# Activation sums one per step, and down-weight sums in five pieces over nine steps, in a hybrid encoder layer

## The edit

Three things change in the gate and up steps. The five activation sums of a group are formed in five consecutive steps, not in three (2, 2, 1), and SyncE's store of them moves two steps on. The down-weight sums, which were two operations of 1024 columns and one of 512, become five of 512, in steps 0, 1, 3, 4 and 5 of a cycle that is nine steps long, not ten; their store is issued in three parts. And SyncE looks at the down-weight load and stores of a step before the gate or up load and the activation store of that step, not after them.

```diff
--- before.py
+++ after.py
@@ -102,7 +102,7 @@
 
 
 DOWN = (4, 2, 5, 7, 1, 6, 3)
-WD_EVERY = 10
+WD_EVERY = 9
 WD_SLOT = {5: 0, 2: 1, 6: 2, 7: 3, 1: 4}
 DOWN_TARGETS = {m: [(c, 0.5 * sign) for c, sign in COPIES.get(m, ())]
                 + [(c, 0.5 if op == ALU.add else -0.5) for c, op in ADDS.get(m, ())] for m in PRODUCTS}
@@ -596,18 +596,21 @@
                 if j == 0:
                     sp.wait_ge(s_n, 2 * DC)
                 if j >= 2:
-                    sp.wait_ge(s_wd_out, 32 * (j - 1))
+                    sp.wait_ge(s_wd_out, 48 * (j - 1))
                 sp.dma_start(wd_raw[j % 2][:], t["w1_down"][j]).then_inc(s_wd_in[j % 2], 16)
 
-            def wd_store(j):
-
-                sp.wait_ge(s_wd_sum, 3 * (j + 1))
-                sp.dma_start(wd_dram[j, :, 0:4, :], wd_sum[:]).then_inc(s_wd_out, 16)
-                sp.dma_start(wd_dram[j, :, 4, :], wd_raw[j % 2][:, 0, 0:512]).then_inc(s_wd_out, 16)
+            def wd_store(j, x):
+
+                sp.wait_ge(s_wd_sum, 5 * j + (2, 4, 5)[x])
+                if x < 2:
+                    src, of = wd_sum[:, 2 * x:2 * x + 2, :], slice(2 * x, 2 * x + 2)
+                    sp.dma_start(wd_dram[j, :, of, :], src).then_inc(s_wd_out, 16)
+                else:
+                    sp.dma_start(wd_dram[j, :, 4, :], wd_raw[j % 2][:, 0, 0:512]).then_inc(s_wd_out, 16)
 
             def h_again(parts):
 
-                sp.wait_ge(s_wd_out, 32 * GROUPS)
+                sp.wait_ge(s_wd_out, 48 * GROUPS)
                 for i in parts:
                     of = slice(2 * i, 2 * i + 2)
                     sp.dma_start(h[:, of, :], x_cols[:, of, :]).then_inc(s_h, 16)
@@ -639,17 +642,19 @@
             next_load(2)
             next_load(3)
             for s in range(14, LAST):
+                j, x = divmod(s - 14, WD_EVERY)
+                if x == 0 and j < GROUPS:
+                    wd_load(j)
+                for part, at in enumerate((22, 25, 26)):
+                    i, x = divmod(s - at, WD_EVERY)
+                    if x == 0 and 0 <= i < GROUPS:
+                        wd_store(i, part)
                 k, x = divmod(s + 10, len(PRODUCTS))
                 if x == 0 and 4 <= k < len(LOADS):
                     next_load(k)
-                g, x = divmod(s - 19, 2 * len(PRODUCTS))
+                g, x = divmod(s - 21, 2 * len(PRODUCTS))
                 if x == 0 and 0 <= g < GROUPS:
                     store(g)
-                j, x = divmod(s - 14, WD_EVERY)
-                if x == 0 and j < GROUPS:
-                    wd_load(j)
-                if x == 8 and j < GROUPS:
-                    wd_store(j)
             sp.wait_ge(s_const, 16 * N_CONST)
             h_again(range(KH - 1))
             sp.wait_ge(s_mm, LAST + 2)
@@ -1659,9 +1664,8 @@
                     after = s - LAST_OF[g, 1]
                     if after in (1, 2):
                         hidden(g, after - 1)
-                    if after in (3, 4, 5):
-                        for m in ((4, 7), (1, 6), (3,))[after - 3]:
-                            hidden_sum(g, m)
+                    if after in (3, 4, 5, 6, 7):
+                        hidden_sum(g, (4, 7, 1, 6, 3)[after - 3])
                 if s == LAST + 9:
                     hidden_low(0)
                     down_low(0)
@@ -1969,13 +1973,14 @@
                 if x == 0:
                     pool.wait_ge(s_wd_in[j % 2], D_IN0 + 16 * (j // 2 + 1))
                     if j:
-                        pool.wait_ge(s_wd_out, 32 * j)
-                    pool.tensor_tensor(wd_sum[:, 0:2, :], wd[:, 0, :].rearrange("p (a n) -> p a n", a=2),
-                                       wd[:, 1, :].rearrange("p (a n) -> p a n", a=2), ALU.add).then_inc(s_wd_sum, 1)
-                elif x == 1:
-                    pool.tensor_tensor(wd_sum[:, 2:4, :], wd[:, :, 0:512], wd[:, :, 512:], ALU.subtract).then_inc(s_wd_sum, 1)
+                        pool.wait_ge(s_wd_out, 48 * j)
+                half = wd[:, :, 512 * (x % 2):512 * (x % 2 + 1)]
+                if x < 2:
+                    pool.tensor_tensor(wd_sum[:, x, :], half[:, 0, :], half[:, 1, :], ALU.add).then_inc(s_wd_sum, 1)
+                elif x < 4:
+                    pool.tensor_tensor(wd_sum[:, x, :], wd[:, x - 2, 0:512], wd[:, x - 2, 512:], ALU.subtract).then_inc(s_wd_sum, 1)
                 else:
-                    pool.wait_ge(s_wd_sum, 3 * j + 2)
+                    pool.wait_ge(s_wd_sum, 5 * j + 4)
                     pool.tensor_tensor(wd[:, 0, 0:512], wd[:, 0, 0:512], wd[:, 1, 512:], ALU.add).then_inc(s_wd_sum, 1)
 
             w_sums(0)
@@ -1994,8 +1999,8 @@
             for s in range(14, len(STEPS)):
                 w_sums(s)
                 j, x = divmod(s - 20, WD_EVERY)
-                if 0 <= j < GROUPS and x in (0, 2, 4):
-                    wd_sums(j, x // 2)
+                if 0 <= j < GROUPS and x in (0, 1, 3, 4, 5):
+                    wd_sums(j, (0, 1, 3, 4, 5).index(x))
             def square_add(k):
 
                 pool.wait_ge(s_sq, k + 1)
```

## The program it belongs to

```python
def swiglu(x, wg, wu, wd):
    return (jax.nn.silu(x @ wg) * (x @ wu)) @ wd

for layer in range(DEPTH):          # DEPTH = 1, D_MODEL = 1024, D_FF = 2816, 1040 tokens
    h = h + 0.5 * swiglu(rmsnorm(h, g_ffn1[layer]), w1_gate[layer], w1_up[layer], w1_down[layer])
    n = rmsnorm(h, g_mix[layer])
    proj = n @ w_in[layer]
    ...
    out_a = swa_mixer(q_a, k_a, v_a, sinks[layer], bias_band, valid_band, bias_meta)
    out_b = mla_mixer(c_q, c_kv, k_r, g_q_lora[layer], w_uq[layer], g_kv_lora[layer],
                      w_uk[layer], w_uv[layer], cos, sin, chunk_all)
    h = h + jnp.concatenate([out_a, out_b], axis=-1) @ w_o[layer]
    h = h + 0.5 * swiglu(rmsnorm(h, g_ffn2[layer]), w2_gate[layer], w2_up[layer], w2_down[layer])
return rmsnorm(h, g_final)[:, N_META:]
```

## Where the time went without the edit

| | before |
|---|---|
| time, median of 3 runs | 997.1 us (993.62 to 1000.59) |
| profiled execution | 988.96 us; span of its slowest core (2) 987.2 us |
| TensorE matmul busy | 922.4 us, 93% |
| VectorE / ScalarE / GpSimd busy | 693.6 / 408.4 / 359.6 us |
| low part of the weights, L1572 | 113.9 us in 110 operations, 1036 ns each |
| weight sums on GpSimd, L1964 | 167.1 us in 110 operations, 1528 ns each |
| mean granted clock, dies 0 and 1 | 0.947 and 0.980 |

### Profiler output for the unedited kernel

One profiled execution on the slowest core, in us unless ns is written; L12 is line 12 of the kernel. 1 busy time (PEld: TensorE's weight loads), 2 busy tenths in 40 slices (PEclk: granted clock), 3 DMA queues, 4 the chain that ended last, 5 costly groups with the idle time before them and its releaser, 6 DMA issues.

```text
span 987.2 us, 15947 instructions; the slowest of 8 cores (964.8 to 987.2 us)
## 1 busy us (share of the span) xinstructions
PE 922.4 (93%) x6599; PEld 870.8 (88%) x6599; DVE 693.6 (70%) x783; ACT 408.4 (41%) x584; POOL 359.6 (36%) x208
## 2 busy tenths in 40 slices
PE   1769999989999899989999999999999999989997
PEld 1669899989999899989999999999999987568886
DVE  5998967676887868686678656544574956369863
ACT  5443233233323234233336433333431555577662
POOL 2984652645375655654140000000212420045331
PEclk9998888879999999999999999999999999988887
DMA  8004264642625373641467955555543535569960
GB/s 255 12 1 128 90 168 136 214 163 99 202 109 186 120 253 126 227 163 53 163 245 226 305 169 160 188 194 174 193 130 140 177 154 214 202 215 330 327 245 22
DMA packets 48856, 169.79 MB, mean 172 GB/s; under 512 B 6760, under 2 KB 8336, under 8 KB 37008
## 3 DMA queue, kind: packets, MB, share of 16 engines
q1 hardware_dynamic: 48752, 168.76, 50.5%
q0 software_dynamic: 32, 0.01, 0.0%
HBM read 133.30 MB, written 35.46 MB: 171 GB/s over the span
## 4 chain that ended last, share of the span: by engine, by line
PE 70%; DVE 15%; issue 5%; DMA 3%; ACT 2%; POOL 0%; SPq 0%; DVEq 0%; POOLq 0%; ACTq 0%
PE ps L755 22%; PE ps L756 21%; PE ps L757 21%; DVE w_lo L1572 4%; DVE act_sums L1598 2%; DMA wd_dram<-wd_raw 2%; DVE x_lo L1565 2%; DVE c L1583 1%; PE ps L1065 1%; DVE n_f L1701 1%; DVE n_lo L1688 1%; PE ps L1080 1%; DMA d_in<-wd_dram 1%; DMA w_raw<-in_w_gate_dram 1%; DVE b L1559 1%
## 5 line engine op out<-in xcount | busy, mean ns | idle before, releaser
L755 PE MATMUL ps<-x_hi,w_hi 128*128 128x260 f32 x1232 | 364.9, 296 | 31.7 <-DVE w_lo L1572 22.5
L756 PE MATMUL ps<-x_lo,w_hi 128*128 128x260 f32 x1232 | 359.6, 292 | 0.0
L757 PE MATMUL ps<-x_hi,w_lo 128*128 128x260 f32 x1232 | 358.7, 291 | 0.0
L755 PEld LDWEIGHTS ps<-x_hi,w_hi 128*128 128x128 f32 x1232 | 246.0, 200 | 40.0 <-DVE w_lo L1572 27.3
L757 PEld LDWEIGHTS ps<-x_hi,w_lo 128*128 128x128 f32 x1232 | 246.9, 200 | 0.0
L756 PEld LDWEIGHTS ps<-x_lo,w_hi 128*128 128x128 f32 x1232 | 246.7, 200 | 0.0
L1964 POOL TENSOR_TENSOR w_sum<-w_raw 128x512 f32<-128x512 f32 x110 | 167.1, 1528 | 157.0 <-DVE w_lo L1572 122.2
L755 PE MATMUL ps<-a_hi,d_hi 128*128 128x260 f32 x616 | 175.1, 284 | 1.5 <-DVE a_lo L1610 1.3
L757 PE MATMUL ps<-a_hi,d_lo 128*128 128x260 f32 x616 | 174.6, 283 | 0.0
L756 PE MATMUL ps<-a_lo,d_hi 128*128 128x260 f32 x616 | 174.4, 283 | 0.0
L1583 DVE TENSOR_TENSOR c<-c,ps 128x520 f32<-128x520 f32 x176 | 117.6, 688 | 53.3 <-PE ps L757 46.2
(11 more groups left out here) (222 smaller groups left out, 1301.3 us busy)
## 6 DMA issues: line engine op xcount, KB each, us to landing
raw<-in_w_slabs_dram SPq DMA_DIRECT2D x33, 1024.0 KB, 9.1
a_in<-act_dram SPq DMA_DIRECT2D x35, 520.0 KB, 5.6
d_in<-wd_dram SPq DMA_DIRECT2D x25, 512.0 KB, 4.6
act_dram<-act_sums SPq DMA_DIRECT2D x11, 1040.0 KB, 7.8
wd_raw<-in_w_down_dram SPq DMA_DIRECT2D x11, 1024.0 KB, 12.1
wd_dram<-wd_sum SPq DMA_DIRECT2D x11, 1024.0 KB, 8.4
w_raw<-in_w_gate_dram SPq DMA_DIRECT2D x10, 1024.0 KB, 6.2
w_raw<-in_w_up_dram SPq DMA_DIRECT2D x10, 1024.0 KB, 6.1
```

Of the source, the lines that this page charges most:

```text
L755: pe.matmul(o, wh, xh, start=first, stop=False)
L756: pe.matmul(o, wh, xl, start=False, stop=False)
L757: return pe.matmul(o, wl, xh, start=False, stop=last)
```

## A guess before measuring

TensorE was taken to bound the first feed-forward stage, starved by late weight halves. Shorter GpSimd waits (4 to 6 us) and even VectorE load (5 us) give 10 us, less 3.5 us: about 6 us net, 991 us, range 983 to 999.

## Measured

The edit saved 1.1% of the run time.

The kernel after the change takes 987.2 us (median of 5 runs, 984.92 to 992.49), the kernel before on the same chip 997.21 us (5 runs). The ratio is 0.9885, 95% interval 0.9856 to 0.9913: 1.15% faster, 11.5 us.

What follows compares the result with a forecast made beforehand.

Steps and rivals of the forecast that it cites:

- shorter waits of GpSimd: Down-weight loads, first feed-forward stage: nine-step cycle cuts GpSimd's longest waits to about 6 us, returning 4 to 6 us.
- even load of VectorE: Activation sums: one per step and shorter GpSimd operations return some 0.5 us in each of ten groups, 5 us.
- late store: Group 9's store, two steps later, delays the first hidden reload: ScalarE stands about 5.8 us, TensorE loses 3 to 4.
- the prediction's first cause: First feed-forward stage: GpSimd waits 13.65 and 11.26 us for a down-weight load, weight sums queue behind, weight halves reach TensorE late.
- The clock: TensorE's clock, over the whole gain: it may take a part of the 6 us net; no size given.

## Afterwards

### Why the prediction had the right sign and too small a gain

The forecast was 991 us, 6 us faster, in a range of 983 to 999 us; measured were 987.2 us and 11.5 us, 1.15% faster. The time lies in the range, but in the outcome that was given a chance of 0.23 (faster by over 1%); 0.68 stood on a smaller change. Its sum was 4 to 6 us from shorter waits of GpSimd, 5 us from an even load of VectorE, less 3.5 us for a late store. That the sum came within 6 us is in part luck: the first term had the wrong sign and the second was far too small, and the two errors offset each other.

**The main cause.** TensorE waits for the low parts of the weights, which VectorE makes, and they are late where VectorE has a burst at the end of a group and a GpSimd operation stretches it. With an activation sum between them, two low parts lay 4.0 us apart on the mean of core 2 before and 3.1 us after, with a step of TensorE worth 2.9 us. TensorE's idle time from 100 to 440 us fell from 16.2 to 4.0 us on the mean of the cores. A part of that fall comes from a lower clock after the change: at like clocks it was 18.4 us before (four cores at 0.97 and 0.98) and 10.4 us after (the changed kernel on a second chip, eight cores at 0.99 and 1.00). To this come the stretches right behind long waits, in which the granted clock read 0.50: 24 on the eight cores before, none after (one on the second chip), worth by estimate 7 us on the four cores named. Spreading the activation sums alone made the kernel 0.64% faster (0.9936, 0.9895 to 0.9977), the five short operations alone 0.75% (0.9925, 0.9886 to 0.9964). Both together, in the ten-step cycle of before, ran at 959.4 and 960.8 us where the kernel before takes 983 us (two runs, no interval), and TensorE idled 2.9 us although GpSimd still waited 65.2 us for its loads on core 2, against 68.8 before; with the stores in three parts and the new order of SyncE added, still in ten steps, the ratio was 0.9795 (0.9748 to 0.9842). The two ratios alone multiply to 0.986, so together they seem to be worth more than apart; the intervals are too wide to size this.

That GpSimd's wait for a load starved TensorE, the prediction's first cause, was true in the smaller part of the cases. In the kernel before, three of TensorE's 14 waits on core 2 from 100 to 440 us, 3.6 of 16.9 us, stood directly behind such a wait (at 187.0, 309.6 and 409.7 us), and there the low part was stretched too, to 2.1 to 2.7 us, by the GpSimd operations on the block that had come.

**Wrong: the nine-step cycle shortens GpSimd's waits and returns 4 to 6 us.** The prediction followed where the loads fall and left out that the first sum of a block also waits until the last store of the block before has landed. From the last sum of a block to the first of the next lay six steps before (4 to 10) and lie four after (5 to 9), and SyncE comes to the last store four steps later in its order (step 26 of the first block, not 22). That makes this store end the wait: GpSimd's waits for down-weight blocks on core 2 rose from 68.8 to 88.4 us. With the whole down-weight part but the activation sums as before, the kernel was 0.55% slower than before (1.0055, 1.0021 to 1.0089) and TensorE idled 25.3 us from 100 to 440 us. In the changed kernel, going back to ten steps alone gave 5.2 us (969.6 to 964.4 us). So this term had the wrong sign: about 5 us lost, not 4 to 6 us returned. With the activation sums as before, the nine steps, the stores in three parts and SyncE's new order together made the kernel with five short operations 1.3% slower, about 13 us. What the last two cost or return, each by itself, was not measured.

**Too small: the even load of VectorE, 5 us.** This term was sized at 0.5 us in each of ten groups, from sums of 1.55 us a pair in a calm step. In a burst beside GpSimd a pair took 4.19 us and a low part 2.88 us. The cut to short operations was hardly priced, and alone it was worth 7.4 us, the spread sums alone 6.3 us. Since the first term was negative, this one carried more than the whole gain. The sum also held nothing for the clock that shorter waits give back.

**Right in kind, somewhat large: the late store.** Forecast were 5.8 us in which ScalarE stands for the first hidden block, and 3 to 4 us of TensorE. Measured were 5.83 us of ScalarE and 3.0 us of TensorE on core 2, but 1.7 us on the mean of the cores from 440 to 530 us, and 2.4 us on the second chip. With the sums of that one group back on three steps ScalarE's wait and all of these 2.4 us were gone; the time itself did not settle it.

**The clock** was named as what might take a part. Die 1 ran at a mean of 0.913 in the profiled execution after and 0.980 in that before. On the second chip, where all cores had 0.98 or more in the profiled execution, the changed kernel's ratio was 0.986 (0.9802 to 0.9919) against 0.9885 here: the intervals overlap, so a loss to the clock is neither shown nor excluded. What the prediction did not have is the other direction: waits that are gone no longer pull the clock down to 0.50 behind them.

### What to carry to other kernels

Where an engine feeds TensorE with one result per step, look at the distance between two such results in its worst burst, not at its busy share: here VectorE was 70% busy over the kernel and late all the same, and moving sums out of a burst and halving the operations of its neighbour returned the gain while the waits for transfers stayed as long. Price a contended operation by its longest rows, not by its calm ones. Before a cycle is shortened, list every condition of its first operation, the stores of the round before included: a list of waits by releaser shows which of them comes last. Count a long wait of TensorE for more than its length where the granted clock falls behind it.

### What the runs showed of the hardware

- On core 2 a VectorE operation of two SBUF inputs, 0.68 us alone, took 2.88 us beside a 1024-column GpSimd operation of 2.60 us and at most 1.83 us where all GpSimd operations had 512 columns; an addition with an input in PSUM kept 0.68 to 0.70 us beside either.
- Right behind waits of TensorE of 1.8 to 3.5 us the granted clock read 0.50 (1.2 GHz) in 24 stretches of eight cores before the change, and matmuls started 0.22 us apart; at a granted clock of 1.00 they started 0.12 us apart, at 0.81 0.13 us.
- Idle time depends on the granted clock: in one execution of one kernel, from 100 to 440 us, six cores at a clock of 1.00 idled 8.7 to 11.7 us and two at 0.91 idled 5.0 and 3.3 us. A feeder that is late at one clock is less late at a lower one, so idle times are best compared at like clocks.
